# Gate one-hot rows of a PEER layer: half of the first-key rows compared in one VectorE operation and scaled on ScalarE

**Profile.** How to read it: one execution, slowest core, us unless ns; L and a number is a source line. 1 busy time by engine, 2 the same in 40 slices (tenths; PEclk the granted TensorE clock), 3 DMA queues, 4 the chain that set the end, 5 groups by cost and what they waited for, 6 DMA issues and landing times.

```text
span 3139.6 us, 28832 instructions
## 1 busy us (share of the span) xinstructions
PE 2767.9 (88%) x7948; PEld 1336.0 (43%) x7948; DVE 2212.8 (70%) x4695; ACT 444.1 (14%) x751; POOL 1411.8 (45%) x1147
## 2 busy tenths in 40 slices
PE   5999889899776066389999999999999999999996
PEld 3444444444433065334444444444444444444442
DVE  4201322218999699558888888888798887888888
ACT  1112454540000033200000010000010000000000
POOL 0000121212544500057666656666667665776653
PEclk9999999999998599789999999999999999999998
DMA  4111100000000034899999999999999999999995
GB/s 179 47 47 60 41 14 14 27 11 31 27 21 1 0 107 127 254 377 407 406 408 406 406 397 393 408 402 404 369 408 408 408 408 372 407 408 397 409 410 222
DMA packets 281827, 788.84 MB, mean 251 GB/s; under 512 B 22672, under 2 KB 88976, under 8 KB 281744
## 3 DMA queue, kind: packets, MB, share of 16 engines
q0 software_dynamic: 148608, 541.13, 43.8%
q1 hardware_dynamic: 93568, 141.56, 12.7%
q10 hardware_dynamic: 39568, 105.27, 8.7%
HBM read 741.74 MB, written 46.14 MB: 251 GB/s over the span
## 4 chain that ended last, share of the span: by engine, by line
PE 69%; issue 10%; DVE 9%; POOL 5%; ACT 3%; DMA 3%; DVEq 0%; SPq 0%; ACTq 0%; POOLq 0%
PE bank L906 28%; PE bank L895 27%; PE bank L722 5%; DVE arena L1136 4%; POOL arena L465 3%; PE bank L799 3%; DVE arena L1133 2%; PE bank L768 2%; PE bank L747 2%; POOL arena L469 2%; DMA arena<-in_peer_u,idx_u 1%; DMA gates_scratch<-arena 1%; ACT arena L563 1%; ACT arena L561 1%; ACT arena L571 1%
## 5 line engine op out<-in xcount | busy, mean ns | idle before, releaser
L895 PE MATMUL bank<-arena 128*128 128x512 f32 x2048 | 902.7, 594 | 40.9 <-DMA arena<-in_u_tiles 40.9
L906 PE MATMUL bank<-arena 128*128 128x512 f32 x2048 | 901.0, 593 | 6.0 <-DVE arena L1184 6.0
L490 POOL DMA_INDIRECT arena<-in_peer_u,idx_u x512 | 584.9, 1142 | 700.6 <-DVE arena L1167 331.2
L1167 DVE SCALAR_TENSOR_TENSOR arena<-arena 128x1024 f32<-128x1024 f32 x512 | 624.4, 1224 | 228.2 <-DMA arena<-in_peer_u,idx_u 201.4
L1175 DVE SCALAR_TENSOR_TENSOR arena<-arena,act_g 128x1024 f32 (+1 forms) x512 | 658.9, 1287 | 8.9 <-DVE act_g L1159 8.0
L495 POOL DMA_INDIRECT arena<-in_peer_v,idx_v x512 | 567.0, 1107 | 163.4 <-issue 163.1
L895 PEld LDWEIGHTS bank<-arena 128*128 128x128 f32 x2048 | 390.1, 191 | 532.8 <-issue 490.4
L906 PEld LDWEIGHTS bank<-arena 128*128 128x128 f32 x2048 | 389.7, 190 | 497.3 <-issue 488.3
L677 ACT ACTIVATE arena<-bank 128x512 f32<-128x512 f32 x128 | 76.5, 598 | 1501.5 <-PE bank L895 1485.8
L838 PE MATMUL bank<-arena 128*128 128x512 f32 x512 | 227.5, 603 | 1.1 <-ACT arena L580 1.1
L1190 DVE TENSOR_TENSOR arena<-arena,bank 128x512 f32<-128x512 f32 x256 | 167.8, 678 | 75.5 <-PE bank L906 75.2
(11 more groups left out here) (124 smaller groups left out, 1982.8 us busy)
## 6 DMA issues: line engine op xcount, KB each, us to landing
arena<-in_u_tiles ACTq DMA_DIRECT2D x128, 512.0 KB, 6.9
arena<-in_peer_v SPq DMA_DIRECT2D x32, 2048.0 KB, 15.6
gates_scratch<-arena SPq DMA_DIRECT2D x8, 4096.0 KB, 22.9
arena<-gates_scratch ACTq DMA_DIRECT2D x128, 256.0 KB, 8.2
arena<-in_wq_chunks SPq DMA_DIRECT2D x16, 512.0 KB, 3.3
arena<-in_peer_u,idx_u POOLq DMA_INDIRECT x512, 9.2
arena<-in_peer_v,idx_v POOLq DMA_INDIRECT x512, 9.6
arena<-in_x SPq DMA_DIRECT2D x8, 512.0 KB, 4.1
```

The lines of the kernel that those rows point to most:

```text
L490: pool.indirect_dma_start(u_ring[:, k % U_RING, :], None, peer_u, bass.IndirectOffsetOnAxis(ap=idx_u[:, u_par, k:k + 1], axis=0)).then_inc ...
L895: mm = pe.matmul(bank[:, q % 2, :], ut_ring[:, q % 2, c, :], hT[:, c, DT:SEQ], start=(c == 0), stop=(c == DCH - 1))
L906: mm = pe.matmul(bank[:, 2 + o % OUT_RING, :], act_ring[:, s, cols(o // 2)], vt_ring[:, s, cols(o % 2, HALF)], start=(q == 0), stop=(q == ...
L1167: dve.scalar_tensor_tensor(row, row, 1.0, of_block(x1_all, b), ALU.mult, ALU.mult, accum_out=hid[:, par, k:k + 1]).then_inc(u_free, 1)
```

**Starting point.**

| what | before |
|---|---|
| time, median of 3 | 3140.84 us (3140.13 to 3140.98) |
| the profiled execution's own time | 3141.17 us |
| its span | 3139.6 us |
| TensorE busy, whole span | 2767.9 us, 88% |
| VectorE busy, whole span | 2212.8 us, 70% |
| ScalarE busy, whole span | 444.1 us, 14% |
| gate stage: first to last start of the key-2 comparison | 1093.1 to 1293.9 us |
| gate stage, 1195 to 1245 us: VectorE / TensorE / ScalarE busy | 50.0 / 32.6 / 16.6 us |
| granted TensorE clock in that stretch | 1.00 |
| reload of x1 (4 MB), issue to landing | 12.8 us |
| first gather issued, once all gates are stored | 1331.82 us |

**Task.**

```python
h = layer_norm(x)                                   # 1024 tokens x 1024
h = layer_norm(ALPHA * h + hybrid_mixer(h))         # pooling + stick-breaking attention
# PEER: 8 heads, top 16 of 128 keys in each half, 256 candidates -> top 16
q = (x @ w_query).reshape(T, 8, 2, 128)
scores = einsum('thpc,pnc->thpn', q, sub_keys)
expert_idx = key1 * 128 + key2                      # 16384 experts
gate = softmax(best_s)
hid = einsum('td,thkd->thk', x, u_table[expert_idx])
act = gelu(hid) * gate
out = layer_norm(ALPHA * x + einsum('thk,thkd->td', act, v_table[expert_idx]))
```

**Change tried.** Per batch, the first-key rows of tokens 4 to 7 are compared without gates in one `tensor_tensor` of 512 elements, ahead of the key-2 comparison. ScalarE then multiplies each of these four rows, in place, by its token's gates (`activation` Copy with a per-partition scale). Tokens 0 to 3 are made as before. ScalarE's program is written out for all 64 batches, in the order scale n, copy n-1, and TensorE waits for the scaled rows too.

```diff
+DVE_GATED = 4
@@ ScalarE
-            def gates_of_two_blocks(i):
-                for slot in range(2):
-                    need(act, gates_stored[slot], 32 * i)
-                    for t in range(BLOCK_BATCHES):
-                        act.wait_ge(gates_done, BLOCK_BATCHES * (2 * i + slot) + t + 1)
-                        for kh in range(2):
-                            m = act.activation(gates[slot][kh][...], bank[...], ACT.Copy)
-                        m.then_inc(gates_copied, 1)
-            peeled(act, DENSE // 2, gates_of_two_blocks)
+            def scale_keys(n):
+                act.wait_ge(key1_plain, n + 1)
+                for k in range(DVE_GATED, BATCH):
+                    hot = key1_hot[:, n % HOT_RING, k // 4, k % 4, :]
+                    m = act.activation(hot, hot, ACT.Copy, scale=pick_rows[:, 2, n * BATCH + k:n * BATCH + k + 1])
+                m.then_inc(key1_scaled, 1)
+
+            def copy_gates(n):
+                b, t = n // BLOCK_BATCHES, n % BLOCK_BATCHES
+                if t == 0:
+                    need(act, gates_stored[b % 2], 32 * (b // 2))
+                act.wait_ge(gates_done, n + 1)
+                for kh in range(2):
+                    m = act.activation(gates[b % 2][kh][...], bank[...], ACT.Copy)
+                m.then_inc(gates_copied, 1)
+
+            scale_keys(0)
+            for n in range(1, BATCHES):
+                scale_keys(n)
+                copy_gates(n - 1)
+            copy_gates(BATCHES - 1)
@@ TensorE, gates_of_ring
                     pe.wait_ge(key1_gated, n + 1)
+                    pe.wait_ge(key1_scaled, n + 1)
                     pe.wait_ge(key2_ready, n + 1)
@@ VectorE, hot_batch
+                dve.tensor_tensor(key1_hot[:, slot, 1], iota_k[:].unsqueeze(1).broadcast_to([P, BATCH - DVE_GATED, N_KEYS]),
+                                  pick_rows[:, 0, t * BATCH + DVE_GATED:(t + 1) * BATCH].unsqueeze(2).broadcast_to([P, BATCH - DVE_GATED, N_KEYS]),
+                                  ALU.is_equal).then_inc(key1_plain, 1)
                 dve.tensor_tensor(key2_hot[:, slot], ..., ALU.is_equal).then_inc(key2_ready, 1)
-                for k in range(BATCH):
+                for k in range(DVE_GATED):
                     m = dve.tensor_scalar(key1_hot[:, slot, k // 4, k % 4, :], iota_k[:], pick_rows[:, 0, ...],
                                           pick_rows[:, 2, ...], ALU.is_equal, ALU.mult)
```

More of the change, by code:

```diff
@@ L286, in layer_kernel @@
         key1_gated = sem("key1_hot_gated")
+        key1_plain = sem("key1_hot_of_scalar_ready")
+        key1_scaled = sem("key1_hot_scaled")
         key2_ready = sem("key2_hot_ready")
@@ L630, in _ @@
                 act.activation(pick_rows[:, r, :], bank[:, r, :], ACT.Copy).then_inc(picks_kept, 1)
-            def gates_of_two_blocks(i):
-                for slot in range(2):
-                    need(act, gates_stored[slot], 32 * i)
-                    for t in range(BLOCK_BATCHES):
-                        act.wait_ge(gates_done, BLOCK_BATCHES * (2 * i + slot) + t + 1)
-                        for kh in range(2):
-                            m = act.activation(gates[slot][kh][:, :, t * BATCH:(t + 1) * BATCH],
-                                               bank[:, 2 * (t % HOT_RING):2 * (t % HOT_RING) + 2, :].rearrange("p b (t n) -> p n (b t)", n=N_KEYS)[:, kh * KEY_HALF:(kh + 1) * KEY_HALF, :],
-                                               ACT.Copy)
-                        m.then_inc(gates_copied, 1)
-            peeled(act, DENSE // 2, gates_of_two_blocks)
+            def scale_keys(n):
[10 more added lines that the diff above has]
+                for kh in range(2):
+                    m = act.activation(gates[b % 2][kh][:, :, t * BATCH:(t + 1) * BATCH],
+                                       bank[:, 2 * (n % HOT_RING):2 * (n % HOT_RING) + 2, :].rearrange("p b (t n) -> p n (b t)", n=N_KEYS)[:, kh * KEY_HALF:(kh + 1) * KEY_HALF, :],
+                                       ACT.Copy)
+                m.then_inc(gates_copied, 1)
[4 more added lines that the diff above has]
+            copy_gates(BATCHES - 1)
             act.wait_ge(x1_back, 16)
```

**Effect.** The edit saved 0.89% of the run time.

The kernel with the change takes 3113.67 us (median of 4, 3111.57 to 3114.77) against 3140.91 us (median of 4, 3140.13 to 3144.17) for the kernel before: 27.2 us less. The ratio is 0.9911, with a 95% interval of 0.9893 to 0.9928. The profiled execution took 3113.48 us, with a span of 3111.9 us.

What follows compares the result with a forecast made beforehand. The prediction took VectorE to bound the gate stage: -27 us there and +1.5 us for overlap of the x1 reload with the last store, about -25.5 us, giving 3115.3 us, range 3109 to 3123.

Steps and rivals of the forecast that it cites:

- VectorE sets the pace: Gate stage: VectorE works without a gap, 3.19 us a batch falling to 2.77, so the stage loses 64 x 0.42 = 27 us.
- The price of the merged comparison: Gate stage, VectorE: the added 512-element comparison costs an estimated 0.60 us, half of 1.14 us plus some fixed part.
- ScalarE fits beneath: Gate stage: four scalings cost at most 1.2 us, with the copies 2.3 us a batch, under VectorE's 2.77.
- The slower case of the forecast: Gate stage: scalings cost 0.6 us each, ScalarE needs 3.5 us a batch, time about 3161 us; chance of slower 0.04.
- The ring of four doesn't stall: Gate stage: matmuls, copies, scalings and handoffs loop over two batches in 4.65 us, 2.3 a batch, so no stall.
- The reload of x1 gives back 1 to 2 us: Behind block 2's store: the 12.8 us reload now ends where the last store begins; overlap costs an estimated 1 to 2 us.
- The tile stage, behind the gate stage, only moves forward: Stage after the gate stage: bound by TensorE, it starts earlier and is otherwise unchanged; no term of its own in the sum.

**Why the prediction was nearly right, and where it missed.**

The main cause: VectorE sets the pace of the gate stage, in which the gate matrix is built. The change replaces four gated rows (1.03 us) by one comparison of 512 elements (0.61 us), and VectorE's eight-token batch shortens from 3.188 to 2.763 us; 64 batches give 27.2 us, and the medians differ by 27.2 us. That these agree to a tenth is in part chance: the interval of the ratio spans savings of 22.6 to 33.6 us. The forecast was 25.5 us less, 3115.3 us.

- **VectorE sets the pace.** Right, and shown from both sides: with VectorE's part of the change alone (four rows in one comparison, nothing scaled on ScalarE) the kernel took 3112.97 us; with ScalarE's part alone (scalings and new order, VectorE's eight gated rows kept) it took 3142.08 us. The kernel before took 3140.46 us. With the gates left out altogether VectorE needed 2.27 us a batch, and the stage followed to 2.271 us. VectorE was busy 50.0 of 50 us before and after.
- **The price of the merged comparison.** Predicted 0.60 us for 512 elements and 2.77 us a batch; measured 0.61 and 2.763 us. The price is the distance to the next start; the profiled duration of the new operation is 0.67 us. The Trainium skill, in Perfetto Trace Analysis, section Optimizing Scalar/DVE Operations, puts an overhead of about 60 ns on a VectorE operation on SBUF, with about twice that in the profiled latency. The rows here agree: 1,024 elements cost 1.135 us and 512 cost 0.60 to 0.61 us, so an element costs about 1.04 ns and some 70 ns are fixed; the duration of 0.67 us holds some 0.14 us beyond 512 x 1.04 ns, twice as much.
- **ScalarE fits beneath.** Right. Predicted at most 2.3 us a batch for two copies and four scalings; it needs 0.95 us for the copies and 4 x 0.293 us for the scalings, 2.12 us. The bound held with some luck: it was taken from the duration of an Exp of 128x128, 308 ns, which has no per-partition factor. A scaling's duration is 387 ns; only its pace, 0.293 us, lies under 308 ns. The margin isn't large: with six rows scaled instead of four, ScalarE needed 2.71 us, was busy without a break and set the pace itself. The slower case of the forecast, 0.6 us a scaling and 3161 us, did not come.
- **The ring of four doesn't stall.** The prediction let VectorE run up to four batches ahead of the matmuls without a wait. Right: after its first operation VectorE has no wait in the stage.
- **The reload of x1 gives back 1 to 2 us.** This is the step that failed. The reload is a 4 MB load on the queue that stores the gates, just ahead of the last store. The prediction said that it "now ends where the last store begins" and still charged 1.5 us for an overlap of the two. The reload went out at 1258.59 us and took 13.1 us, to 1271.7; the last store went out at 1272.32 and landed after 30.50 us, against 30.49 before. Nothing was given back, and the 1.5 us are nearly the whole distance between forecast and time, 1.6 us, which is itself within the scatter of the executions. The mechanism is real: with the gates left out altogether, at 2.271 us a batch, the reload went out 5.9 us ahead of the last store, and that store took 34.54 us.
- **The tile stage, behind the gate stage, only moves forward.** Right within half a microsecond: its first matmul came 28.18 us earlier and the end of the span 27.7 us. About 0.95 us of the profiled shift had arisen ahead of the gate stage, where the kernels are alike.

A misleading view: in the kernel before, the view of waits put 21 of 29 waits of TensorE in the gate stage down to ScalarE's copies. In the rows looked at, the copies ended 0.1 us after VectorE's gated rows and belonged to the batch just before, while the program waits for the copies of four batches ago. The reordering of these copies together with the scalings, without VectorE's part, changed nothing (ratio 1.0003, 0.9993 to 1.0012). With six rows scaled, when ScalarE set the pace, the same view put 19 of 29 waits down to VectorE's gated rows; in the one looked at, these belonged to a later batch, and what TensorE needed last were the scalings.

**What to carry to other kernels.**

Where one engine is busy without a gap in a stage and the others have slack, a saved operation is worth its pace (start to start) times its count, and moving the rest to an engine with slack is free until that engine's own sum of paces reaches the stage's; here that came between four and six rows. Price a move by distances between starts in a stretch where the engine doesn't wait: a distance that holds a wait overprices it. Before charging a collision of transfers, put their new start and end times beside each other, and check a releaser that the profile names against the semaphore counts in the program.

**What the runs showed of the hardware.**

- A ScalarE Copy of 128x128 in SBUF with a per-partition scale costs 0.293 us start to start, though 128 elements are a quarter of the 512 that cost 0.475 us from PSUM (0.95 us for two). The profiled duration, 384 to 411 ns, sits near what the Trainium skill gives in ScalarE: Activation LUTs, section What ACT_TABLE_LOAD costs, for an ACTIVATE with a per-partition bias, 280 ns + 0.833 ns an element, an estimated 387 ns; here it is the scale that is per partition.
- When ScalarE is saturated, its profiled durations grow: in the kernel with six scaled rows the median scaling shows 574 ns and goes at 0.293 us, while with four it shows 387 ns. No run shows why. Here the durations of the full engine overstate its work; the distances of starts do not.
- Four gated rows of 128 elements, each an operation with two per-partition scalars, took 1.03 us; one comparison of the same 512 elements without gates takes 0.60 us. The merging alone doesn't account for this: with the 70 ns and 1.04 ns an element above, four separate comparisons would take an estimated 0.81 us. The other 0.22 us lie with the gated form, and no run separates them further.
